# A stick-breaking attention layer: contiguous DRAM rows, and a new order of first keys, output-weight additions and last turns

## The edit

- DRAM layout: xT, w_v and w_qg are laid out on the host so that the rows of one 512 KB transfer follow one another without gaps. The bytes of every transfer and the length of its rows stay.
- First keys: on VectorE, the low parts of the T1 weights come ahead of the sums S3 and S4, and the second low part of the first keys ahead of S4 and of the additions of the second stage.
- Output weights: the cast of weight 2 is issued a step earlier; the negations and additions (add_wo) run in the order 0, 2, 1, 3, each earlier in the list, the first three ahead of the gate of pair 6.
- The end: two output products ahead of the first turn of the last pair, turns 1 and 2 together, the products of pair 1 behind them, those of pair 6 before those of pair 3.

```diff
--- before.py
+++ after.py
@@ -96,7 +96,7 @@
     steps = [*stage(X11_W11), ("k", 0, (0, 0)), ("k", 0, (0, 1)), *stage(X12_W21), ("k", 0, (1, 0)),
              ("k", 0, (1, 1)), *stage(S1_T1), *stage(S4_W22), *stage(S2_T2), *stage(S3_T3), *stage(X22_T4, 0),
              ("qg", 0, 0), ("qg", 0, 1), ("split_w", 1, (K_, 0)), ("split_w", 1, (QG_, 0)), *stage(X22_T4, 1),
-             ("turn_qg", 0, 0), ("split_w", 1, (QG_, 1)), *stage(X22_T4, 2, 3), ("z", 0, 0), ("v_rest", 0, 0),
+             ("turn_qg", 0, 0), ("split_w", 1, (QG_, 1)), *stage(X22_T4, 2, 3), ("v_rest", 0, 0), ("z", 0, 0),
              ("k", 1, (0, 0)), ("split_v", 0, 0), ("z", 0, 1), ("z", 0, 2), ("split_v", 1, 0)]
     for p in range(1, PAIRS - 1):
         o = p - 1
@@ -107,15 +107,15 @@
                   ("z", p, 0), ("k", p + 1, (0, 0)), ("split_v", p + 1, 0), ("z", p, 1), ("z", p, 2)]
     p, o = PAIRS - 1, PAIRS - 2
     steps += [("k", p, (0, 1)), ("k_read", p, 0), ("turn_w", o, 0), ("turn_read", o, 0), ("split_wo", 4, 0),
-              ("qg", p, 0), ("qg", p, 1), ("split_wo", 5, 0), ("turn_w", o, 1), ("turn_read", o, 1), ("add_wo", 0, 0),
-              ("k", p, (1, 0)), ("turn_qg", p, 0), ("split_wo", 6, 0), ("turn_w", o, 2), ("turn_read", o, 2),
-              ("split_wo", 7, 0), ("add_wo", 2, 0), ("k", p, (1, 1)), ("k_read", p, 1), ("z", p, 0), *values(o),
-              ("gate", o, 0), ("z", p, 1), ("z", p, 2), ("add_wo", 1, 0), ("add_wo", 3, 0), ("out", 0, 0),
-              ("out", 0, 1), ("out", 2, 0), ("out", 2, 1), ("turn_w", p, 0), ("turn_read", p, 0), ("out", 4, 0),
-              ("out", 4, 1), ("turn_w", p, 1), ("turn_read", p, 1), ("out", 5, 0), ("out", 5, 1), ("out", 1, 0),
-              ("out", 1, 1), ("turn_w", p, 2), ("turn_read", p, 2), ("split_res", 0, 0), *values(p), ("gate", p, 0),
-              ("out", 3, 0), ("out", 3, 1), ("residual", 0, 0), ("out", 6, 0), ("out", 6, 1), ("out", 7, 0),
-              ("out", 7, 1)]
+              ("add_wo", 0, 0), ("qg", p, 0), ("qg", p, 1), ("split_wo", 5, 0), ("turn_w", o, 1), ("turn_read", o, 1),
+              ("add_wo", 2, 0), ("k", p, (1, 0)), ("turn_qg", p, 0), ("split_wo", 6, 0), ("turn_w", o, 2),
+              ("turn_read", o, 2), ("split_wo", 7, 0), ("add_wo", 1, 0), ("k", p, (1, 1)), ("k_read", p, 1),
+              ("z", p, 0), *values(o), ("gate", o, 0), ("z", p, 1), ("z", p, 2), ("add_wo", 3, 0), ("out", 0, 0),
+              ("out", 0, 1), ("out", 2, 0), ("out", 2, 1), ("out", 4, 0), ("out", 4, 1), ("turn_w", p, 0),
+              ("turn_read", p, 0), ("out", 5, 0), ("out", 5, 1), ("turn_w", p, 1), ("turn_read", p, 1),
+              ("turn_w", p, 2), ("turn_read", p, 2), ("split_res", 0, 0), ("out", 1, 0), ("out", 1, 1), *values(p),
+              ("gate", p, 0), ("out", 6, 0), ("out", 6, 1), ("out", 3, 0), ("out", 3, 1), ("residual", 0, 0),
+              ("out", 7, 0), ("out", 7, 1)]
     return steps
 
 
@@ -312,7 +312,7 @@
             return tile[:, 2 * h:2 * h + 2, :]
 
         def w_quadrant(q, j, n):
-            return w_v[q, :, j * HALF:(j + n) * HALF].rearrange("p (j c) -> p j c", j=n)
+            return w_v[q, j // 2, :, j % 2 * HALF:(j % 2 + n) * HALF].rearrange("p (j c) -> p j c", j=n)
 
 
         def v_tiles(quad, t, n):
@@ -408,13 +408,13 @@
         @block.sync
         def _(sp):
             def load_x(q, h):
-                cols = slice(2 * h * HALF, 2 * (h + 1) * HALF)
-                sp.dma_start(two(x_quad[q], h), xT[q, :, cols].rearrange("p (j c) -> p j c", j=2)).then_inc(
+                sp.dma_start(two(x_quad[q], h), xT[q, h].rearrange("p (j c) -> p j c", j=2)).then_inc(
                     x_loaded[q][h], 16)
 
             for j in range(J):
-                sp.dma_start(x_quad[XA][:, j, :], xT[XA, :, j * HALF:(j + 1) * HALF]).then_inc(xa_loaded[j], 16)
-                sp.dma_start(t_sum[:, j, :], w_v[WA, :, j * HALF:(j + 1) * HALF]).then_inc(w11_loaded[j], 16)
+                cols = slice(j % 2 * HALF, (j % 2 + 1) * HALF)
+                sp.dma_start(x_quad[XA][:, j, :], xT[XA, j // 2, :, cols]).then_inc(xa_loaded[j], 16)
+                sp.dma_start(t_sum[:, j, :], w_v[WA, j // 2, :, cols]).then_inc(w11_loaded[j], 16)
             sp.dma_start(k0_raw[:, :], w_k[0]).then_inc(k0_loaded, 16)
             for h in HALVES:
                 load_x(XB, h)
@@ -1127,14 +1127,14 @@
             for h in HALVES:
                 x_sums("S2", h)
             for h in HALVES:
+                wv_low(S1_T1, h)
+            for h in HALVES:
                 x_sums("S3", h)
+            k_low(0, 1)
             for h in HALVES:
                 x_sums("S4", h)
-            for h in HALVES:
-                wv_low(S1_T1, h)
             for t in range(QH):
                 add_v(X12_W21, t)
-            k_low(0, 1)
 
             for h in HALVES:
                 xs_low(S4_W22, h)
@@ -1263,12 +1263,12 @@
                 else:
 
                     pool.wait_ge(qg_done, p - 1)
-                pool.dma_start(qg_hi[p % 2][:, unit(u)], w_qg[p, :, unit(u)]).then_inc(qg_cast[p % 2][u], 16)
+                pool.dma_start(qg_hi[p % 2][:, unit(u)], w_qg[p, u]).then_inc(qg_cast[p % 2][u], 16)
 
             def add_qg(p, u):
 
                 pool.wait_ge(qg_negated, 2 * p + u + 1)
-                pool.dma_start(qg_lo[:, unit(u)], w_qg[p, :, unit(u)], accum_op=ALU.add).then_inc(qg_added[u], 16)
+                pool.dma_start(qg_lo[:, unit(u)], w_qg[p, u], accum_op=ALU.add).then_inc(qg_added[u], 16)
 
             def cast_k(p):
                 if p == 1:
@@ -1341,8 +1341,10 @@
                     cast_k(p + 2)
                 elif step == "qg" and i == 1 and p == PAIRS - 2:
                     cast_wo(0)
+                elif step == "k_read" and i == 0 and p == PAIRS - 1:
+                    cast_wo(2)
                 elif step == "qg" and i == 1:
-                    for e in (2, 1, 3):
+                    for e in (1, 3):
                         cast_wo(e)
                 elif step == "add_wo":
                     add_wo(p)
@@ -1361,10 +1363,11 @@
     rows = x[0, ::-1]
     q, k, v, g = (w_in[0].reshape(KT, P, 4, PAIRS, P)[:, :, n].transpose(2, 1, 0, 3) for n in range(4))
     shared = {
-        "xT": rows.T.reshape(2, J, P, 2, HALF).transpose(3, 0, 2, 1, 4).reshape(4, P, J * HALF),
-        "w_qg": np.concatenate([q, g], axis=3).reshape(PAIRS, P, 2 * DM),
+        "xT": rows.T.reshape(2, 2, 2, P, 2, HALF).transpose(4, 0, 1, 3, 2, 5).reshape(4, 2, P, 2 * HALF),
+        "w_qg": np.concatenate([q, g], axis=3).reshape(PAIRS, P, 2, DM).transpose(0, 2, 1, 3),
         "w_k": k.reshape(PAIRS, P, DM),
-        "w_v": w_in[0, :, 2 * DM:3 * DM].reshape(2, J, P, 2, HALF).transpose(0, 3, 2, 1, 4).reshape(4, P, J * HALF),
+        "w_v": w_in[0, :, 2 * DM:3 * DM].reshape(2, 2, 2, P, 2, HALF).transpose(0, 4, 1, 3, 2, 5).reshape(
+            4, 2, P, 2 * HALF),
         "w_out": w_out[0].reshape(PAIRS, P, DM),
         "ln_g": np.asarray(ln_g),
         "ln_b": np.asarray(ln_b),
```

## The program it belongs to

```python
proj = x @ w_in                              # 1024 x 1024 @ 1024 x 4096
q, k, v, g = split(proj, 4)
# each head, each query; "past" are the keys before the query
z = q @ k.T * HEAD_DIM ** -0.5
log_1mb = where(past, log_sigmoid(-z), 0)
rev_cs = cumsum(log_1mb, reverse=True)       # along the keys
w = where(past, exp(log_sigmoid(z) + rev_cs - log_1mb), 0)
o = w @ v
y = (o * silu(g)) @ w_out
out = layer_norm(2 ** 0.25 * x + y, ln_g, ln_b)
```

## Baseline

| what | value |
|---|---|
| time, median of 3 (lowest, highest) | 285.09 us (282.99, 310.58) |
| the profiled execution's own time | 284.16 us |
| its span (slowest core; all cores) | 282.4 us (277.0 to 282.4) |
| PE busy | 255.4 us, 90% |
| DVE busy | 181.8 us, 64% |
| ACT busy | 157.8 us, 56% |
| POOL busy | 72.1 us, 26% |
| HBM read | 48.56 MB, 174 GB/s over the span |
| granted TensorE clock of the 8 cores | 0.970 to 0.982 |

### One profiled run, no edit

The page is one execution under the profiler, slowest core; times in us unless marked ns, Lnnn a source line. Parts: engine busy times, 40 slices in busy tenths (PEclk is TensorE's granted clock), DMA queues, the critical chain, the costliest instruction groups (busy, mean ns, idle before and its releaser), DMA issues.

```text
span 282.4 us, 3594 instructions; the slowest of 8 cores (277.0 to 282.4 us)
## 1 busy us (share of the span) xinstructions
PE 255.4 (90%) x1296; PEld 213.7 (76%) x1296; DVE 181.8 (64%) x267; ACT 157.8 (56%) x271; POOL 72.1 (26%) x100
## 2 busy tenths in 40 slices
PE   8589589799999999799999999999999999967690
PEld 8467368588888888698888888988988888845570
DVE  0425699933395931695957948939659479796066
ACT  2425874355764113288649558576496486892140
POOL 0000031331331321023424237135233252227000
PEclk9999979999999999999999999999999999999597
DMA  5999959999798789419999969679499666861602
GB/s 42 225 239 247 356 116 173 280 211 185 190 183 208 149 228 220 75 7 223 207 246 264 243 128 204 197 195 204 133 263 225 169 105 122 200 100 26 122 0 75
DMA packets 14561, 49.31 MB, mean 175 GB/s; under 512 B 1616, under 2 KB 2000, under 8 KB 14544
## 3 DMA queue, kind: packets, MB, share of 16 engines
q0 software_dynamic: 9792, 35.66, 59.2%
q1 hardware_dynamic: 4752, 13.44, 17.6%
HBM read 48.56 MB, written 0.52 MB: 174 GB/s over the span
## 4 chain that ended last, share of the span: by engine, by line
PE 67%; DVE 10%; DMA 7%; SPq 5%; issue 4%; ACT 3%; POOL 2%; DVEq 0%; POOLq 0%
PE ps L529 25%; PE ps L493 19%; PE ps L553 8%; PE ps L637 5%; DMA w_raw<-in_w_v 5%; PE ps L596 4%; PE ps L611 3%; DVE x_quad L991 3%; PE ps L655 2%; DMA qg_hi<-in_w_out 2%; SPq L416 2%; DVE x_lo L960 2%; SPq L412 2%; DVE v_half L1017 1%; SPq L417 1%
## 5 line engine op out<-in xcount | busy, mean ns | idle before, releaser
L529 PE MATMUL ps<-x_hi,k_slot 128*128 128x512 f32 x224 | 76.0, 400 | 0.0
L529 PEld LDWEIGHTS ps<-x_hi,k_slot 128*128 128x128 f32 x224 | 42.1, 188 | 9.4
L529 PE MATMUL ps<-x_lo,k_slot 128*128 128x512 f32 x112 | 44.3, 395 | 0.0
L1069 DVE TENSOR_TENSOR_SCAN keep<-keep,first 128x512 f32<-128x512 f32 (+1 forms) x24 | 30.6, 1274 | 5.9 <-ACT take L838 5.8
L493 PE MATMUL ps<-wv_hi,xs_hi 128*128 128x512 f32 x64 | 25.0, 391 | 1.6 <-DVE k_both L1038 1.6
L493 PE MATMUL ps<-wv_hi,x_hi 128*128 128x512 f32 x48 | 18.5, 415 | 8.2 <-DVE k_lo L1031 4.3
L1084 DVE TENSOR_TENSOR wt<-ps,wt 128x512 fp32r<-128x512 f32 x24 | 16.4, 688 | 13.5 <-ACT wt L693 13.4
L493 PE MATMUL ps<-wv_hi,xs_lo 128*128 128x512 f32 x64 | 24.9, 390 | 0.0
L493 PE MATMUL ps<-wv_lo,xs_hi 128*128 128x512 f32 x64 | 24.9, 389 | 0.0
L529 PEld LDWEIGHTS ps<-x_lo,k_slot 128*128 128x128 f32 x112 | 21.1, 188 | 4.6
L1271 POOL DMA_DIRECT2D qg_lo<-in_w_qg x16 | 14.0, 877 | 37.7 <-ACT qg_lo L696 37.4
(11 more groups left out here) (140 smaller groups left out, 574.5 us busy)
## 6 DMA issues: line engine op xcount, KB each, us to landing
qg_hi<-in_w_qg POOLq DMA_DIRECT2D x16, 512.0 KB, 7.9
qg_lo<-in_w_qg POOLq DMA_DIRECT2D x16, 512.0 KB, 7.9
k_slot<-in_w_k POOLq DMA_DIRECT2D x14, 512.0 KB, 8.9
x_quad<-in_xT SPq DMA_DIRECT2D x6, 512.0 KB, 14.3
t_sum<-in_w_v POOLq DMA_DIRECT2D x6, 512.0 KB, 8.5
v_half<-in_w_out SPq DMA_DIRECT2D x4, 512.0 KB, 5.1
qg_hi<-in_w_out POOLq DMA_DIRECT2D x4, 512.0 KB, 6.3
x_quad<-in_xT SPq DMA_DIRECT2D x4, 256.0 KB, 9.2
```

What stands on the lines that cost most here:

```text
L529: mm = nc.tensor.matmul(ps[:, bank, :], w, x, start=(k == 0 and product == 0), stop=last)
L1069: nc.vector.tensor_tensor_scan(kept, kept, at, 1.0 if c else 0.0, ALU.mult, ALU.max).then_inc(scanned, 1)
```

## On the chip

Faster: a run takes 3.7% less time than it did.

The changed kernel is faster: 0.963 of the time before, 95% interval 0.954 to 0.972, that is 273.5 us against 283.5 us (medians on the same chip). In some executions of either kernel two cores or more run at a granted clock near 0.88 and the whole takes 10 to 27 us longer, and those are left out of every time and ratio here. The profiled execution took 273.31 us, with a span of 271.5 us.

What follows compares the result with a forecast made beforehand. TensorE was taken to bound the kernel nearly everywhere, so only its waits could shrink: 8.0 (tail) + 1.2 (first keys) + 1.0 (layout) = 10.2 us off the profiled 284.2 us; predicted 274.3 us, range 270.5 to 279.5.

Steps and rivals of the forecast that it cites:

- the largest term: At the tail of the kernel: waits for output weights and the low clock after them go, 8 us gained.
- The end: At the tail: TensorE's 4.6 and 1.7 us waits for output weights go, with the slow clock after them; 8 us.
- lower clock: After the tail waits: output matmuls at granted clock 0.50, with last-pair turns and values, cost about 2.4 us more.
- Weight 3: At the tail: its addition stays behind the gate, lands at about 263.5, so out 3 waits; about 0.6 us returned.
- First keys: At the first keys: TensorE's 1.6 us wait for k_both shrinks as VectorE makes the second low part sooner; 1.2 us.
- the third sum's reload starts some 3.5 us later, but has slack: At the first keys: the reload's later start, some 3.5 us, was taken to be covered by slack.
- The layout: Loads before 36 us: DMA busy at 249 GB/s from 21 to 28 us, addresses draw together; 1 us gained.

## Looking back

### Why the prediction was right, and which of its steps were not

The total was right: 274.3 us forecast, 273.5 us measured. That it came so close is luck: two large errors in the first 100 us cancelled, and only the largest term was sound.

The main cause of the gain is the end. TensorE had waited 4.6 us and 1.7 us for output weights that a DMA adds onto their negation. The long wait was for weight 1, whose addition GpSimd issued only behind the gate of pair 6, where it waits for other engines. The short one was for weight 2, whose addition stood ahead of the gate already but was issued only at 248.0 us, behind the negation of ScalarE; in the changed kernel it is issued at 237.5. With both additions earlier both waits are gone, and the clock does not fall there: six output matmuls take 1.39 us where they took 2.90. With this part alone, the new order of turns and products included, the kernel took 277.8 us against 284.7 (ratio 0.976, 0.970 to 0.981); the change without it took 279.4 us. So the end is worth 5.9 to 6.9 us, and with the casts, negations and additions moved alone 4.0 us of that were there already (280.8 us against 284.8).

Point by point:

- The end, forecast 8.0 us. Mechanism right, over-sized by 1 to 2 us. From the first output product to TensorE's end 7.6 us went: the two waits, and about 2 us of lower clock (forecast 2.4; TensorE's busy time in this stretch was 17.4 to 17.6 us on six cores and 18.3 and 18.4 on two, and it is 15.6 on the five cores of the changed kernel whose clock stays at full speed there). Against that, the last scores wait for k_both 2.4 us instead of 0.7 on the slowest core, and the stretch before the output products is 0.9 us longer. The forecast did not have this. The chain of the slowest core shows how: ScalarE's list now has the negation of weight 1 ahead of the high parts of the last keys, and the cast that it needs, issued at 234.96 us, landed only 8.82 us later. Taking that wait away was not tried.
- Weight 3, forecast to give 0.6 us back. It cost nothing: its addition was issued at 254.85 us and landed 5.5 us later, at about 260.3, and TensorE came to it at 260.5, behind the products of pair 6; no core waited for it. With the additions moved but the products in their old order five cores did wait, 0.8 to 1.5 us.
- First keys, forecast to gain 1.2 us, and "the third sum's reload starts some 3.5 us later, but has slack". This step failed: there was no slack. The reload (of the third value weights, by SyncE, once VectorE has made the sums S3) is issued at 43.3 us, against 38.0 with VectorE's old order and all else as changed (medians of the cores), so 5 us later. And it meets GpSimd's additions: its second half takes 11.5 us to land on the slowest core, where it took 7.4 in the kernel before, ScalarE waits 10.5 us for the two halves, and TensorE 1.3 to 4.6 us behind that on the eight cores. With VectorE's old order the kernel took 270.6 us instead of 273.5: the new order costs 3 us. With only the sums S3 put back in front it took 268.1 us, so it is the place of S3 that costs. The early low part of the keys by itself does its work: with it the wait for k_both at the first sum product, 2.7 to 3.0 us with the old order, is gone on six cores (0.4 and 0.8 us on the other two), and the first queries start at 90.0 us, with the old order at 93.6. The Trainium skill, page "DMA: Bandwidth & Descriptors", section "Issuing engines are not separate DMA queues", says that transfers of SyncE, ScalarE and GpSimd run on the same 16 DMA engines and interleave; the trace agrees, with a landing of 11.5 us for a transfer issued by SyncE among those of GpSimd and 7.7 us when issued 3 us ahead of them.
- The layout, forecast 1.0 us. The term was mis-sized: it is 5 to 6 us. The forecast took it from a rate of 249 GB/s at a full DMA share, which was the lowest of the eight cores in that stretch (249 to 327), and it names no number of the stretches ahead, where the rates differed more. With the old layout alone put back the one execution that can be compared took 279.8 us, and TensorE ended 5.2 us later on the die that could be compared. From 7 to 14 us the cores' mean rate rose from 286 to 339 GB/s, and all of that at four cores: 1, 3, 5 and 7 had run at 224 to 235 (DMA share 0.91 to 0.94), the others at 333 to 359 (1.00 to 1.03), and now all run at 324 to 352. From 14 to 21 us the mean rose from 265 to 310, and there the four cores with a share near 1.0 rose too, from 286 to 294 up to 307 to 313. The bytes, row lengths and packets are the same, so a full DMA share was no sign that the rate could not rise. The Trainium skill, page "DMA: Bandwidth & Descriptors", section "Latency and other measured facts", reports slower copies where the DRAM rows of a tile lie a large power of two apart, 512 KiB and more, and advises padding or contiguous tiles; here the rows lay 8 KB apart and were 4 KB long (2 KB in the first eight loads), so this case shows a cost at a distance far below 512 KiB. Which property of the memory is behind it, and why only half of the cores were slow, no run here tells.
- The first scores, not in the forecast at all. The diff also moves the last additions of the values ahead of the first scores of pair 0 (`v_rest` before `z`). TensorE's 1.4 us wait at the scores of pair 0 (for v_half), which the kernel before has on every core, is gone in every kernel with this move and stays in the two others without it, and from the first queries to those of the last pair it takes 133.6 us instead of 135.3: 1.7 us.

Put together: 5.9 to 6.9 for the end, 5.2 to 6.3 for the layout, 1.7 for the first scores, less 2.9 for VectorE's early order, is 9.9 to 12.0 us; 10.0 were measured.

### What to carry to other kernels

Look first for an in-order engine that issues a transfer behind a step in which it waits for others; moving such issues forward, with the products put in a fitting order, took 6 us out of 284 here, and about 2 of them were the lower clock behind the wait. Before an instruction is moved later, follow what its result starts, down to the landing of a transfer in its new company: a "slack" read from a quiet stretch is not the slack in a crowded one. And contiguous DRAM rows for each transfer are worth a try even where the DMA engines are already shown as busy all the time.

### What the runs showed of the hardware

- A DMA share near 1.0 is not a rate. With 4 KB rows that lay 8 KB apart core 3 ran at 249 GB/s from 21 to 28 us, at a share of 1.01; with the rows one behind the other it ran at 314, at 0.97. With the old layout the cores also differed (224 to 359 GB/s from 7 to 14 us, and 217 to 337 when it alone was put back), with the new one they did not (324 to 352).
- In the kernel before, the granted clock of TensorE was at the lower of its two levels (0.50, which is 1.2 of 2.4 GHz) from 264 to 268 us on the slowest core, behind a wait of 4.6 us that ended at 263.7. The clock fell within that wait (1.00 from 260 to 262 us, 0.52 from 262 to 264). By the busy times given above this cost about 2 us, an estimate. Behind the wait of 1.7 us some ten microseconds earlier the clock stayed at 1.00, and six such matmuls took 1.63 us where they took 2.90.
